# Expert weights loaded by pairs in halves, with eight pairs scattered in place of four

### Which function is being tuned?

```python
group = top_k(x @ w_gr + b_gr, 1)
expert, gate = top_k(router logits of that group, 2)     # softmax weights
for each block of rows of one expert e:
    y = (silu(xb @ w_gate[e]) * (xb @ w_up[e])) @ w_down[e]   # 1024 -> 256 -> 1024
out[token] += y * gate                                    # for both choices
```

### Which lines change?

The gate-up weights of a pair are laid out on the host as two halves of the contraction (k 0 to 3, k 4 to 7) holding both experts, and are loaded and waited for by half. Three gate-up places are used in rotation up to the ninth pair, and two after it. The down weights of a pair are one load. Eight pairs are scattered (`NS`), so combining starts four pairs later, and two fetches a pair bring rows back from pair 8 on. Warming matmuls before and in the routing are changed in number and width; the zeroing of the row buffers and two transposes are moved.

```diff
-NS = 4
+NS = 8
 G0 = NS // 2
-        WARM = (3, 1)
+        WARM = (3, 14, 2)
-        GATE_UP_AFTER = {0: 4, 1: 3}
+        GATE_UP_AT = [(1, 0, 2)[r % 3] if r <= NS else r % 2 for r in range(PAIRS)]
+        GATE_UP_AFTER = {r: min(n for n in range(r + 1, PAIRS) if GATE_UP_AT[n] == GATE_UP_AT[r]) for r in range(PAIRS) if GATE_UP_AT[r] in GATE_UP_AT[r + 1:]}
-        FETCH_AT = [NS + j if NS + 2 * C < PAIRS else NS + j // 2 * 2 for j in range(2 * C)]
+        FETCH_AT = [NS + (j if NS + 2 * C < PAIRS else j // 2) for j in range(2 * C)]
...
+                def load_gate_up(r, h, row_bytes=None, experts=slice(0, 2)):
+                    b, cols = GATE_UP_AT[r], slice(2048 * experts.start, 2048 * experts.stop)
+                    src = w_gate_up[bass.ds(l, 1), r:r + 1, h:h + 1].rearrange("a b c p n -> (a b c p) n")
+                    sp.dma_start(gate_up_w[b][h][:, cols], src[:, cols], max_dma_last_dim=row_bytes).then_inc(gate_up_in[b][h], 16)
+
+                def load_down(r, row_bytes=None):
+                    src = w_down[bass.ds(l, 1), r:r + 1].rearrange("a b p n -> (a b p) n")
+                    sp.dma_start(down_w[r % 2], src, max_dma_last_dim=row_bytes).then_inc(down_in[r % 2], 16)
...
                     for r in range(PAIRS):
-                        nxt = GATE_UP_AFTER.get(r, r + 2)
-                        if r != 2 and nxt < PAIRS:
+                        if r in GATE_UP_AFTER:
+                            sp.wait_ge(half_ps, seen * PAIRS + (r + 1))
+                            sp.nop(nofuse=True)
+                            load_gate_up(GATE_UP_AFTER[r], 0)
                             sp.wait_ge(gate_up_ps, seen * (2 * PAIRS) + (2 * r + 4))
                             sp.nop(nofuse=True)
-                            gate_up_of(nxt)
+                            load_gate_up(GATE_UP_AFTER[r], 1)
                         if r + 2 < PAIRS:
                             sp.wait_ge(y_ps, seen * (4 * PAIRS) + (4 * r + 8))
                             sp.nop(nofuse=True)
-                            down_of(r + 2)
+                            load_down(r + 2)
...
-                pool.wait_ge(out_ps, l * 8 + 8)
-                for b in range(4):
-                    pool.memset(xrows[:, b, :], 0.0)
...
+                    pool.wait_ge(first_ready, seen + (l + 1))
+                    for b in range(2):
+                        pool.memset(xrows[:, b, :], 0.0)
...
+                warm(WARM[0], 256)
                 route_chunk(C - 1, 1).then_inc(router_ps, 1)
...
-                warm(WARM[0], 512)
+                warm(WARM[1], 256)
                 pe.wait_ge(tri_ones_ready, l + 1)
                 pe.wait_ge(picks_ready, l * C + C)
...
-                warm(WARM[1], 512)
+                warm(WARM[2], 256)
...
                 def gate_up(seen, r):
...
                     for k in range(KD):
                         if k % 4 == 0:
+                            loads, upto = gate_up_loads(r, k // 4)
+                            pe.wait_ge(gate_up_in[GATE_UP_AT[r]][k // 4], seen * loads + upto)
                             pe.wait_ge(xs_done[k // 4], seen * PAIRS + (r + 1))
...
+                        if k == 3:
+                            m.then_inc(half_ps, 1)
...
                         if i >= G0:
                             combine(seen, i, units[0:2])
-                        elif r < PAIRS - 1:
+                        hidden_transposes(seen, r)
+                        if r < PAIRS - 1:
                             row_transposes(seen, r + 1, 1)
-                        hidden_transposes(seen, r)
                         if i >= G0:
-                            if r < PAIRS - 1:
-                                row_transposes(seen, r + 1, 1)
                             combine(seen, i, units[2:4])
                         down(seen, r)
```

More of the change, by code:

```diff
@@ L259, in encoder_kernel @@
         gates = gates_.rearrange("p (j m t) -> p j m t", j=2, m=2)
-        slot = [ring[:, 0:SLOT], ring[:, SLOT:], slots23[:, 0:SLOT], slots23[:, SLOT:]]
+        whole = ring, slots23
+        gate_up_w = [[b[:, h * 4096:(h + 1) * 4096] for h in range(2)] for b in whole] + [[arena[:, at:at + 4096] for at in (hT_at, soft_at)]]
+        down_w = [b[:, 8192:12288] for b in whole]
         xsT = xsT_.rearrange("p (n k s) -> p n k s", n=2, k=KD)
@@ L264, in encoder_kernel @@
         back = xrows[:, 2:4, :]
-        extra = [arena[:, at:at + 4096] for at in (soft_at, hT_at)]
         sent = arena[:, chosen_at:chosen_at + 4 * T].rearrange("p (b d) -> p b d", b=2)
@@ L360, in encoder_kernel @@
         rows_sent, back_in = [sem(f"rows_sent{b}") for b in range(2)], [sem(f"back_in{k}") for k in range(2)]
-        rows_clear = sem("rows_clear")
         choice_filled = sem("choice_filled")
@@ L365, in encoder_kernel @@
         first_ready, htok_in, htok_whole = sem("first_ready"), sem("htok_in"), sem("htok_whole")
-        gate_up_in = [sem(f"gate_up_in{i}") for i in range(6)]
-        down_in = [sem(f"down_in{i}") for i in range(4)]
+        gate_up_in = [[sem(f"gate_up_in{b}{h}") for h in range(2)] for b in range(3)]
+        down_in = [sem(f"down_in{b}") for b in range(2)]
+        half_ps = sem("half_ps")
         gate_up_ps, y_ps = sem("gate_up_ps"), sem("y_ps")
@@ L384, in encoder_kernel, with gate_up_loads @@
         N_PARAM = 8
-        WARM = (3, 1)
+        WARM = (3, 14, 2)
         ROUTING_ROW = 4096
-        GATE_UP_AFTER = {0: 4, 1: 3}
+        GATE_UP_AT = [(1, 0, 2)[r % 3] if r <= NS else r % 2 for r in range(PAIRS)]
+        GATE_UP_AFTER = {r: min(n for n in range(r + 1, PAIRS) if GATE_UP_AT[n] == GATE_UP_AT[r]) for r in range(PAIRS) if GATE_UP_AT[r] in GATE_UP_AT[r + 1:]}
+        def gate_up_loads(r, h):
+            loads = [32 if (n, h) == (0, 1) else 16 for n in range(PAIRS) if GATE_UP_AT[n] == GATE_UP_AT[r]]
+            return sum(loads), sum(loads[:1 + sum(GATE_UP_AT[n] == GATE_UP_AT[r] for n in range(r))])
         UNITS = 8 * (GROUPS - G0)
-        FETCH_AT = [NS + j if NS + 2 * C < PAIRS else NS + j // 2 * 2 for j in range(2 * C)]
+        FETCH_AT = [NS + (j if NS + 2 * C < PAIRS else j // 2) for j in range(2 * C)]
         LATE = PAIRS - NS
@@ L514, in _ @@
                                 sp.dma_start(choice_rows[k * T + b * S:k * T + (b + 1) * S, :], y[0, :, :]).then_inc(choice_filled, 16)
[L516 to L531, removed]
+                def load_gate_up(r, h, row_bytes=None, experts=slice(0, 2)):
[5 more added lines that the diff above has]
+                    sp.dma_start(down_w[r % 2], src, max_dma_last_dim=row_bytes).then_inc(down_in[r % 2], 16)
+                FIRST, SECOND = slice(0, 1), slice(1, 2)
                 sp.wait_ge(merge_ps, l * KD + KD - 1)
                 sp.nop(nofuse=True)
-                load_gate_up(0, 0)
-                load_down(0, 0)
+                load_gate_up(1, 0)
                 sp.wait_ge(merge_ps, l * KD + KD)
@@ L542, in _ @@
                 load_gate_up(1, 1)
-                load_gate_up(2, 2)
-                load_down(2, 2)
+                load_gate_up(0, 0)
+                load_gate_up(0, 1, None, FIRST)
                 sp.wait_ge(out_ps, l * 8 + 4)
                 sp.nop(nofuse=True)
-                load_down(1, 1)
+                load_down(0)
                 sp.wait_ge(out_ps, l * 8 + 8)
                 sp.nop(nofuse=True)
-                load_gate_up(3, 3, ROUTING_ROW)
-                load_down(3, 3, ROUTING_ROW)
+                load_gate_up(0, 1, ROUTING_ROW, SECOND)
+                load_down(1, ROUTING_ROW)
                 sp.wait_ge(router_ps, l * C + C)
                 sp.nop(nofuse=True)
-                load_gate_up(5, 5, ROUTING_ROW)
+                load_gate_up(2, 0, ROUTING_ROW)
                 sp.wait_ge(rows_out, (l + 1) * (16 * C))
@@ L560, in _ @@
                 sp.nop(nofuse=True)
-                load_gate_up(4, 4, ROUTING_ROW)
+                load_gate_up(2, 1, ROUTING_ROW)
                 sp.wait_ge(passes_ready, l + 1)
@@ L580, in _ @@
                         again = sp.snap(passes_before)
[L581 to L584, removed]
                         sp.wait_ge(y_ps, again * (4 * PAIRS) + 4)
                         sp.nop(nofuse=True)
-                        gate_up_of(1)
-                        down_of(1)
+                        for r in range(2):
+                            load_gate_up(r, 0)
+                            load_gate_up(r, 1, None, FIRST if r == 0 else slice(0, 2))
+                            if r == 0:
+                                load_gate_up(r, 1, None, SECOND)
+                            load_down(r)
                         sp.wait_ge(combine_ps, again * UNITS)
@@ L592, in _ @@
                         sp.nop(nofuse=True)
-                        load_gate_up(5, 5)
+                        load_gate_up(2, 0)
                         sp.dma_start(htok_flat, token_rows.rearrange("(c p) n -> p c n", p=P)).then_inc(htok_in, 16)
@@ L599, in _ @@
```

(47 more changed lines are left out.)

### What did one profiled run look like?

The page is one execution under the profiler, slowest core; times in us unless marked ns, Lnnn a source line. Parts: engine busy times, 40 slices in busy tenths (PEclk is TensorE's granted clock), DMA queues, the critical chain, the costliest instruction groups (busy, mean ns, idle before and its releaser), DMA issues.

```text
span 1270.2 us, 16042 instructions
## 1 busy us (share of the span) xinstructions
PE 1207.5 (95%) x5866; PEld 803.8 (63%) x5866; DVE 543.7 (43%) x916; ACT 417.2 (33%) x878; POOL 295.4 (23%) x340
## 2 busy tenths in 40 slices
PE   5999999999989899999999999999999999899996
PEld 5976777888875334444588677688888633344443
DVE  3446444442462124544464554434443511354435
ACT  3426752321332222222252477422222322222222
POOL 4465630000011222221323656100000122222110
PEclk9999999999999999999999999999999999999998
DMA  9501055334648999999912100423363699999991
GB/s 305 183 5 50 1 183 158 80 89 138 265 169 314 389 422 421 422 422 424 371 40 93 51 1 1 135 83 98 100 245 153 241 407 410 423 421 422 422 380 69
DMA packets 107968, 285.91 MB, mean 225 GB/s; under 512 B 14469, under 2 KB 76421, under 8 KB 92465
## 3 DMA queue, kind: packets, MB, share of 16 engines
q1 hardware_dynamic: 97024, 262.15, 53.8%
q0 software_dynamic: 9568, 17.99, 4.0%
q10 hardware_dynamic: 1296, 4.72, 1.0%
HBM read 290.01 MB, written 16.79 MB: 242 GB/s over the span
## 4 chain that ended last, share of the span: by engine, by line
PE 71%; DMA 19%; DVE 4%; ACT 2%; issue 1%; DVEq 1%; POOL 1%; ACTq 1%; SPq 0%; POOLq 0%
PE bank L1431 67%; DMA arena<-w_gate_up 12%; DMA ring<-w_gate_up 5%; PE bank L1578 2%; PE bank L1716 1%; DMA ring<-w_in 1%; PE bank L1640 1%; DVE small L1186 1%; ACTq L938 1%; DVE w_chunk_low L1055 1%; ACT arena L931 0%; DVE arena L1182 0%; ACT w_chunk_high L799 0%; PE bank L1495 0%; DVEq L1337 0%
## 5 line engine op out<-in xcount | busy, mean ns | idle before, releaser
L1431 PE MATMUL bank<-arena 128*64 128x512 f32 (+5 forms) x1506 | 310.2, 499 | 17.1 <-DMA arena<-w_gate_up 8.5
L1431 PEld LDWEIGHTS bank<-arena 128*64 128x64 f32 (+2 forms) x1506 | 144.5, 153 | 163.4 <-issue 141.3
L1431 PE MATMUL bank<-ring,arena 128*64 128x512 f32 (+1 forms) x736 | 172.0, 596 | 9.4 <-DMA ring<-w_gate_up 6.0
L1431 PEld LDWEIGHTS bank<-ring,arena 128*64 128x64 f32 (+1 forms) x736 | 55.2, 139 | 112.8 <-issue 110.9
L1370 DVE TENSOR_TENSOR arena<-arena,bank 128x256 f32<-128x256 f32 x32 | 13.5, 421 | 231.7 <-ACT arena L990 231.7
L1431 PE MATMUL bank<-hT_gate_low,w_chunk_high 128*128 128x512 f32 x256 | 101.6, 397 | 1.5 <-issue 1.2
L1431 PE MATMUL bank<-hT_gate_high,w_chunk_high 128*128 128x512 f32 x256 | 101.1, 395 | 0.0
L1431 PE MATMUL bank<-hT_gate_high,w_chunk_low 128*128 128x512 f32 x256 | 101.1, 395 | 0.0
L1431 PE MATMUL bank<-y_parts,chosen 128*128 128x512 f32 x384 | 99.2, 403 | 0.3
L990 ACT ACTIVATE arena<-bank 128x256 f32<-128x256 f32 x32 | 12.3, 384 | 215.0 <-PE bank L1431 215.0
L1055 DVE TENSOR_TENSOR w_chunk_low<-ring,w_chunk_high 128x3072 fp32r<-128x3072 f32 x14 | 47.0, 3358 | 81.3 <-ACT w_chunk_high L799 81.3
(11 more groups left out here) (245 smaller groups left out, 2113.4 us busy)
## 6 DMA issues: line engine op xcount, KB each, us to landing
arena<-w_gate_up SPq DMA_DIRECT2D x36, 2048.0 KB, 19.0
ring<-w_gate_up SPq DMA_DIRECT2D x28, 2048.0 KB, 19.4
ring<-w_down SPq DMA_DIRECT2D x32, 1024.0 KB, 18.4
arena<-w_down SPq DMA_DIRECT2D x32, 1024.0 KB, 19.3
ring<-w_in SPq DMA_DIRECT2D x34, 512.0 KB, 6.3
arena<-w_out SPq DMA_DIRECT2D x8, 1024.0 KB, 6.2
ring<-w_in SPq DMA_DIRECT2D x4, 1024.0 KB, 12.9
ring<-w_oa SPq DMA_DIRECT2D x16, 256.0 KB, 2.8
```

The lines of the kernel that those rows point to most:

```text
L1431: return pe.matmul(out, lhsT, rhs, start=first, stop=last)
```

### How long did it take before?

| what | value |
|---|---|
| median of three runs | 1272.25 us (1271.23 to 1272.45) |
| profiled execution, own time | 1272.01 us |
| its span | 1270.2 us |
| TensorE (PE) busy | 1207.5 us, 95% |
| VectorE (DVE) busy | 543.7 us, 43% |
| ScalarE (ACT) busy | 417.2 us, 33% |
| GpSimd (POOL) busy | 295.4 us, 23% |
| chain that ended last | PE 71%, DMA 19%, DVE 4% |
| weight loads on the chain | 12% into the arena, 5% into the ring |
| combine products | 384 matmuls, mean 403 ns |
| bytes moved by DMA | 285.91 MB |

### Faster or slower?

The edit cost 1.1% of the run time.

The changed kernel takes 1285.5 us (median of 4 runs, 1284.28 to 1286.89), beside 1272.35 us for the kernel before on the same chip: a ratio of 1.0109, 95% interval 1.0097 to 1.0121. It is slower by 13 us. The profiled execution has a span of 1285.0 us.

A forecast was written before the change was run, and what follows sets the result against it. It took full DMA engines as the bound, TensorE almost equally tight: 6.7 + 3.5 + 2 + 1.5 - 5, about 8.5 us a layer at best, 6 to 7 after imperfect overlap, 13 over two layers, so 1259 us, range 1246 to 1273.

The forecast's parts named there:

- TensorE's lag behind the last weights: End of the pairs in layer 1: last gate-up weights there near 1230.4 us, used from about 1237.1; about 6.7 us can go.
- halves: Gate-up product: the first four steps run before the second half of the weights lands, worth about 3.5 us.
- warming: Start of the expert stage: longer warming should hold the clock and start the loop of loads about 2 us sooner.
- an early gap: Early pairs' loads: loading pair 3 before pair 4 fills a gap, 1 to 2 us, entered as 1.5.
- added rows: Expert stage: four more scattered pairs write and fetch back some 2.1 MB, costing 5 us a layer on full DMA engines.
- counted its gain twice: Expert stage of both layers: 6 to 7 us a layer after imperfect overlap, so 13 us over two layers.
- The clock part: Start of the expert stage: longer warming should hold the clock that fell to 0.76.
- The strongest counter-case: Pairs 9 to 12: late rows delay the hidden product, traffic moves last landing 5 us a layer; about 1284 us; slower 0.17.

### Why was the prediction wrong?

The forecast was 1259 us, from four gains a layer (6.7 us of TensorE's lag behind the last weights, 3.5 us by halves, 2 us by warming, 1.5 us by an early gap) less 5 us for added rows, of which it took 6 to 7 us a layer. Measured were 1285.5 us, beside 1272.35 before.

**The main cause.** The added traffic of rows. In the expert stage the DMA engines run full (88.9 MB at 423 GB/s between 400 and 610 us), and each byte of scattered and fetched rows pushes back a byte of weights. With the rows of the four added pairs left out, and all else as changed, the kernel took 1272.85 us in place of 1285.5 (the result then lacks their part). The two ratios to the kernel before, 1.0109 and 1.0016, differ by 0.0093, or 11.8 us of 1272. The bytes account for 4.27 MB at 423 GB/s, which is 10.1 us. With two gate-up places, where the granted clock of the pairs is 0.99 to 1.00 with the rows and without, leaving them out gains as much (ratios 1.0066 and 0.9966, 12.7 us), so their price doesn't come through the clock. The forecast's price of 5 us a layer was about right, and what failed are the gains. The Trainium skill says in DMA: Bandwidth & Descriptors, section Issuing engines are not separate DMA queues, that transfers begun by different engines end up on the same 16 DMA engines and interleave. The trace agrees: with the rows, 2.15 MB more on GpSimd's queue and 2.17 MB less on SyncE's in the same 210 us.

**The second cause.** The ring of three gate-up places, used in rotation up to the ninth pair. With two places from pair 3 on, and all else as changed, the kernel took 1280.75 us (ratio 1.0066 in place of 1.0109, 5.5 us), and with the rows left out as well 1268.34 (0.9966 in place of 1.0016, 6.4 us). In the changed kernel the queue holds gate-up weights of pair r+3 ahead of down weights of pair r+2. The landings around pair 10, from the DMA records of the trace:

```
                 gate-up of pair 10, second half    down of pair 9
changed              499.91 -> 532.64              510.67 -> 538.34
two places           506.68 -> 536.28              496.38 -> 524.58
```

TensorE needs the down weights of pair 9 before the gate-up weights of pair 10. In the changed kernel they land 5.7 us after gate-up weights that it needs later, and with two places 11.7 us before them. The forecast counted 1 to 2 us for loading pair 3 before pair 4, which fills an early gap. It didn't look at what the third place puts in front of the down weights.

In the pairs most of the loss is work at a lower clock. From the first to the last gate-up product of layer 0, first in the changed kernel and then with two places (us, PE busy, PEld, DVE, ACT, POOL, granted clock, DMA share, GB/s):

```profile
399.08:630.19 231.11, 207.74 (x963) 85.58 (x964) 56.70 (x95) 49.31 (x120) 47.51 (x48) 0.96 0.98 410
```

```profile
397.60:621.65 224.05, 202.32 (x963) 82.15 (x963) 57.10 (x95) 49.31 (x121) 47.75 (x48) 0.99 1.00 419
```

The changed kernel takes 7.1 us more here. TensorE is busy for 5.4 us more with the same 963 matmuls, and waits only 1.6 us more. Its waits for down weights come in pieces of up to 4.4 us there, those with two places in pieces of up to 2.2 us, and parts of the stage run at the lower level of the clock, 1.2 GHz: the granted clock is 0.84 at 440 to 460 us, where it is 1.00 with two places. In layer 1 it is 4.9 us more work and 2.1 us more waiting.

That the order of loads brings these waits is read from the landings. A run that put the down weights first took 1288.25 us and so doesn't show it in the time, because it thinned the stream at the start of the loop. But its products took 202.7 us at a clock of 0.99, as with two places, so the lost clock does go with the order.

**The step that failed.** The forecast took the DMA share of 0.77 at 1220 to 1240 us as the moment at which the DMA engines fall idle, 1235.4 us, set the last gate-up weights at 5 us before it, near 1230.4, and so gave TensorE a lag of 6.7 us to make good. That lag doesn't exist. The share is a mean over 16 engines and no edge in time. In 40 slices from 1221 to 1262 us (1.0 us each) the DMA records of the kernel before show the engines falling idle one after another:

```profile
DMA  8998998999987631110000000000000000000000
GB/s 368 496 448 360 472 440 360 464 400 392 448 360 320 264 128 64 48 48 24 0 0 0 0 0 0 0 0 0 0 0 0 0 0 0 0 16 8 0 0 0
```

The rate is below a third at 1235 us, but the last engine works until 1240, and a load is there only when its last part is. The landings of the kernel before say it straight (issue -> landing, us):

```
last gate-up, layer 0    592.67 -> 615.02     product ends 623.09
last gate-up, layer 1   1213.21 -> 1236.15    product ends 1244.20
```

The down weights, the last of all, land at 1241.1 us and not at 1235.4. The last product starts at 1237.1 us, 1.0 us after its weights. It takes 7.1 us, so what TensorE could win was 1.0 us and the 3.5 us of a half: 4.5 us a layer in place of 10.2. With the added rows left out and two gate-up places, the last product ends 4.6 us after the landing of its weights in layer 0 (614.43 and 618.99), where the kernel before has 8.1. So these 4.5 us less 5 for the rows were a draw at best, and the ring made it a loss. In the changed kernel the lag even grew, to 10.2 us in layer 1 (1248.94 to 1259.12): having stood for down weights in pairs 4 to 9, TensorE then needs its own 15.4 us a pair, and up to 17.0 where VectorE is late with fetched rows. With two places it is 4.6 us again (1246.18 to 1250.73).

**What isn't on the path in layer 0.** The prediction counted its gain twice, once a layer. In layer 0 the end of the pairs isn't the end: the first weights of layer 1 are last in the same stream, and GpSimd splits them for about 15 to 19 us before TensorE can start. In the kernel before this path had 2.5 us of slack. TensorE's first product of layer 1 (641.87 us) was released through the normalization, with GpSimd done at 639.35:

```profile
639.09 1.06 ACT arena L803
...
641.12 0.70 DVE hT_in_low L1049
...
641.87 2.53 PE bank L1431 x12
```

With two gate-up places from pair 3 on and the rows still there, the chain runs through the weights:

```profile
616.35 10.15 DMA ring<-w_in
...
627.16 2.71 issue
629.88 1.09 POOL w_in_low L634
...
643.73 1.89 POOLq L635
...
645.75 4.23 PE bank L1425 x12
```

The pairs of layer 0 then end 0.6 us sooner from their start than before the change, and the step from their last product to the first of layer 1 takes 404.3 us in place of 396.2. With the rows left out too it still takes 404.9, so the 5 us won in the pairs of layer 0 are given back there and more; the gain of 4 us comes from layer 1 (218.7 in place of 224.9 us).

**Warming.** The clock part was right and the use of it wrong. At 380 to 390 us the granted clock is 1.00 in place of 0.76. But the first product ends at 399.1 us in the changed kernel and at 397.5 to 399.4 in the runs that vary it, beside 398.4 before. Counted from a load that both kernels issue at the same step of layer 0 (369.70 us before, 371.28 in the changed kernel), that is 0.9 us sooner; in layer 1 (992.75 and 999.69 us) it is 1.1 us later. So there is no gain in sum, in place of 2 us a layer. The warming matmuls fill time that was a wait for VectorE's choices.

**The early gap.** It was there, and it was filled: in the kernel before the stream ran at 372 GB/s in the stretch below, in the changed kernel at 426, and with two places at 426 as well. That is about 2.5 us of the full rate in layer 0, more than the 1.5 that were counted. At 1040 to 1060 us, in layer 1, it ran at 416 and 427 GB/s, which is 0.5 us.

```profile
440.00:460.00 20.00, 18.90 (x96) 7.32 (x94) 3.39 (x6) 5.91 (x16) 4.94 (x5) 1.00 0.92 372
```

**The strongest counter-case.** The way to a slower time that the forecast named was 1284 us, by late fetches and the added traffic. The traffic holds. Late fetches have a part in the pairs: with two pairs of time for each fetch VectorE's waits for rows fell from 12.9 to 1.0 us in layer 0, and the pairs of the two layers took 1.9 and 4.5 us less. The kernel took 1285.67 us all the same, because the last rows were then added behind the last product, for 3.3 us in the step to layer 1 and 2.3 us at the end. What late fetches cost by themselves stays open. The ring, worth some 5 us, isn't in the counter-case, so that its time came so near is luck in part.

### What carries over to other kernels?

Where the DMA engines are full from end to end, count bytes first: work taken off an engine by moving rows through HBM is paid for at the stream's rate, and the engine's gain is capped by its lag behind the last landing. Read that lag from the landing of the last load, not from the mean share of a stretch, and follow the stream past the end of the loop to the loads that queue behind it. A deeper buffer for one of two operands puts its loads ahead of the other's on the queue; look at which operand is needed first. The same waiting in longer pieces can cost TensorE's clock on top, here some 5 us a layer.

### What did the runs show that was not expected?

- The clock fell with a wait of 4.37 us: in the changed kernel the 16 down matmuls behind it took 5.91 us in place of 3.65 (timeline of TensorE; the idle time and its end are in brackets), and the granted clock of 440 to 460 us is 0.84, so part of it ran at 1.2 GHz.

```profile
426.55 3.65 PE L1425 MATMUL bank<-ring,arena 128*64 128x512 f32 x16
...
456.04 5.91 PE L1425 MATMUL bank<-ring,arena 128*64 128x512 f32 x16 [4.37 <-DMA ring<-w_down]
```

- GpSimd stands for 2.71 us between its first and second instruction on layer 1's weights (the "issue" in the chain with two places; the same in the changed kernel and with the rows left out). It had been without work for 41 to 47 us there, but the pause is the same after 14.8 us in the run with fetches farther apart. In the kernel before, whose GpSimd cleared buffers at 610.82 us and then had no work for 12.7 us, there is none, and the split takes 15.0 us from the landing in place of 19.1. The cause is open.
- Rows whose index is out of bounds still make packets, and cost little: with the rows of four pairs left out the software queue has the same 4176 packets between 400 and 610 us and a share of 7.5% for 5.76 MB, beside 9.8% for 7.91 MB. In the kernel before it has 3600 packets there and 7.3% for the same 5.76 MB.
